# Three norm seams of a two-layer block: the row copy of a modulation group placed later, and some modulation on VectorE

### What does this kernel compute?

```python
def modulate(h, shift, scale):
    return h * (1 + scale) + shift

def _layer(x, xc, rows, cols, mod_lat, mod_ctx, lp, last):
    sh1, sc1, gt1, sh2, sc2, gt2 = jnp.split(mod_lat, 6, axis=-1)
    csh1, csc1, cgt1, csh2, csc2, cgt2 = jnp.split(mod_ctx, 6, axis=-1)
    p_l = modulate(rms_norm(x, lp['g_norm1']), sh1, sc1) @ lp['w_in']
    p_c = modulate(rms_norm(xc, lp['g_norm1']), csh1, csc1) @ lp['w_in']
    ...
    x = x + gt1 * _merge((oa[0], ob[0], oc[0], od[0]), g_l, lp['w_branch'], lp['w_out'])
    x = x + gt2 * _mlp(modulate(rms_norm(x, lp['g_norm2']), sh2, sc2), lp['w_mlp1'], lp['w_mlp2'])
    if last:
        return x, None
    ...

# mod = silu(c) @ w_ada[l] + b_ada[l], 6 * 1024 values for each layer; all of it in float32
```

### Which lines change?

The late groups make their row copy one step later, and the plan leaves 12 instead of 8 steps of the following stage ahead of the group's end, so that on ScalarE the copy comes after the modulation and after the evacuation of the first panel; the transpose follows after four steps of the second panel. At the norm2 seam of layer 0 and at the norm1 seam of layer 1, VectorE modulates the latent half of tiles 0, 3 and 6 right after it has scaled the tile, and ScalarE only the context half of these. At the norm2 seam of layer 1, where there is only the latent half, VectorE modulates tiles 3 and 6 and ScalarE skips them. TensorE waits for either engine's semaphore by tile.

```diff
-                e.wait_ge(ready.h, ready.at(k + 1))
+                ready.wait(e, k)
...
+    class Ready:
+        def __init__(self, name, tiles, skipped):
+            self.tiles, self.skipped = tiles, skipped
+            self.act, self.dve = sem(name + "_ready", KT - len(skipped)), sem(name + "_shared", len(tiles))
+
+        def wait(self, e, k):
+            if k not in self.skipped:
+                e.wait_ge(self.act.h, self.act.at(k + 1 - sum(t < k for t in self.skipped)))
+            if k in self.tiles:
+                e.wait_ge(self.dve.h, self.dve.at(self.tiles.index(k) + 1))
...
# stage_ada, act
-                yield from idle(3)
+                yield from idle(4 if late else 3)
                 ps = rows.arrived(e, row_of(n))
                 nc.scalar.activation(ada_rows[:, g % 2, :], ps[:, :P], ACT.Copy).then_inc(rows.freed(row_of(n)), 1)
-                yield
-                yield
+                yield from idle(1 if late else 2)
...
# stage_scale, dve, for each tile k
+                if share and k in share[0].tiles:
+                    ready, of, which = share
+                    e.wait_ge(scaled.h, scaled.at(k + 1))
+                    nc.vector.tensor_scalar(h[:, k, mid], h[:, k, mid], sc_h[:, of, which, k, 1:2],
+                                            mod[:, of, (24 if which else 0) + k, 1:2], ALU.mult, ALU.add).then_inc(ready.dve.h, 1)
...
# stage_modulate, act, for each tile k
                 e.wait_ge(scaled.h, scaled.at(k + 1))
+                if k in ready.skipped:
+                    continue
                 for s, seg in ((0, slice(0, CTX)), (1, mid)):
-                    if seg.start >= tok.start:
+                    if seg.start >= tok.start and not (s and k in ready.tiles):
...
# layer: behind the first norm of a layer, and behind norm2
-        place(stage, 8)
+        place(stage, 12 if behind else 8)
         for late in behind:
             place(late)
...
-            return stage_ada(1, [g], (f"row_{bank}", [bank]), (f"turn_{bank}", [bank]))
+            return stage_ada(1, [g], (f"row_{bank}", [bank]), (f"turn_{bank}", [bank]), late=True)
...
+        ready = Ready("norm", (0, 3, 6) if l == 0 else (3, 6), () if l == 0 else (3, 6))
...
-        place(stage, 8)
+        place(stage, 12)
...
-            place(stage, 16)
+            place(stage, 12)
...
+            ready = Ready("norm", (0, 3, 6), ())
```

More of the change, by code:

```diff
@@ L496, in stage_start, with stage_ada @@
         return Stage("start", 1, pe=pe, act=act, dve=dve, pool=pool)
-    def stage_ada(l, groups, rows=None, turned=None):
+    def stage_ada(l, groups, rows=None, turned=None, late=False):
         if rows is None:
@@ L602, in stage_squares, with stage_scale @@
         return Stage(name, 2, pe=pe, act=act, dve=dve)
-    def stage_scale(name, l, tok, bank, sums_full, final=False):
+    def stage_scale(name, l, tok, bank, sums_full, final=False, share=None):
         n = tok.stop - tok.start
@@ L636, in dve, with stage_modulate @@
                     nc.vector.tensor_tensor(h[:, k, tok], x[:, k, tok], psum[:, bank, :n], ALU.mult).then_inc(scaled.h, 1)
+                if share and k in share[0].tiles:
[3 more added lines that the diff above has]
+                                            mod[:, of, (24 if which else 0) + k, 1:2], ALU.mult, ALU.add).then_inc(ready.dve.h, 1)
             yield
         return Stage(name + "_scale", 2, pe=pe, act=act, dve=dve), scaled
-    def stage_modulate(name, l, which, tok, scaled):
-        ready = sem("norm_ready", KT)
+    def stage_modulate(name, l, which, tok, scaled, ready):
         def act(e):
@@ L653, in act @@
                                                  scale=sc_h[:, l, which, k, s:s + 1])
-                p.then_inc(ready.h, 1)
+                p.then_inc(ready.act.h, 1)
             yield
-        return Stage(name + "_modulate", 1, act=act), ready
+        return Stage(name + "_modulate", 1, act=act)
     def stage_attention(kind, l, q_of, k_of, v_of, out, bias, prob, probT, begin):
@@ L2036, in build @@
     place(first)
-    stage, ready = stage_modulate("norm1_0", 0, 0, full_row, scaled)
+    ready = Ready("norm", (), ())
+    stage = stage_modulate("norm1_0", 0, 0, full_row, scaled, ready)
     place(stage)
@@ L2046, in layer @@
         b_stage, begin_b, up_done = stage_b(l, at, loadable)
-        place(stage, 8)
+        place(stage, 12 if behind else 8)
         for late in behind:
             place(late)
-        place(stage, 40)
+        place(stage, 36 if behind else 40)
         for _ in range(2):
@@ L2143, in late_group @@
         def late_group(g, bank):
-            return stage_ada(1, [g], (f"row_{bank}", [bank]), (f"turn_{bank}", [bank]))
+            return stage_ada(1, [g], (f"row_{bank}", [bank]), (f"turn_{bank}", [bank]), late=True)
         behind = [late_group(8 if l == 0 else 11, 7)]
         place(behind[0], 1)
-        norm, scaled = stage_scale(f"norm2_{l}", l, tok, 6, sums)
+        ready = Ready("norm", (0, 3, 6) if l == 0 else (3, 6), () if l == 0 else (3, 6))
+        norm, scaled = stage_scale(f"norm2_{l}", l, tok, 6, sums, share=(ready, l, 1))
         place(norm)
@@ L2151, in layer @@
             place(stage, 4 - stage.placed)
-        norm, ready = stage_modulate(f"norm2_{l}", l, 1, tok, scaled)
+        norm = stage_modulate(f"norm2_{l}", l, 1, tok, scaled, ready)
         place(norm)
         stage, sums, loadable = stage_mlp(l, tok, at["hid"], at["relu"], ready, at["rstd"])
-        place(stage, 8)
+        place(stage, 12)
         for late in behind:
@@ L2164, in layer @@
             place(behind[0], 1)
-            norm, scaled = stage_scale("norm1_1", 1, full_row, 6, sums)
+            ready = Ready("norm", (0, 3, 6), ())
+            norm, scaled = stage_scale("norm1_1", 1, full_row, 6, sums, share=(ready, 1, 0))
             place(norm)
             place(behind[0], 3)
-            norm, ready = stage_modulate("norm1_1", 1, 0, full_row, scaled)
+            norm = stage_modulate("norm1_1", 1, 0, full_row, scaled, ready)
         else:
```

### What did one profiled run look like?

The page is one execution under the profiler, slowest core; times in us unless marked ns, Lnnn a source line. Parts: engine busy times, 40 slices in busy tenths (PEclk is TensorE's granted clock), DMA queues, the critical chain, the costliest instruction groups (busy, mean ns, idle before and its releaser), DMA issues.

```text
span 2493.0 us, 48205 instructions
## 1 busy us (share of the span) xinstructions
PE 2425.6 (97%) x21704; PEld 1475.6 (59%) x21704; DVE 818.2 (33%) x1729; ACT 600.4 (24%) x1245; POOL 82.8 (3%) x87
## 2 busy tenths in 40 slices
PE   6999999999999999999999999999999999999998
PEld 3554564455555554444444444655757667888887
DVE  2452334253554542121110001433354657421101
ACT  3253323132223311020000001343233333211100
POOL 0000000000100100000000000000000110000000
PEclk9999999999999999999999999999999999999999
DMA  7101111223231434223222223303122112245443
GB/s 288 59 18 68 52 51 51 94 86 132 83 137 65 147 108 161 76 100 103 76 77 79 79 78 121 112 29 108 60 77 71 62 61 70 71 143 169 153 153 108
DMA packets 64396, 238.92 MB, mean 96 GB/s; under 512 B 7008, under 2 KB 8048, under 8 KB 63424
## 3 DMA queue, kind: packets, MB, share of 16 engines
q1 hardware_dynamic: 61824, 220.23, 26.1%
q0 software_dynamic: 2368, 15.61, 1.7%
HBM read 234.76 MB, written 1.05 MB: 95 GB/s over the span
## 4 chain that ended last, share of the span: by engine, by line
PE 94%; DVE 2%; ACT 1%; issue 1%; DMA 1%; SPq 0%; DVEq 0%; ACTq 0%
PE psum L420 92%; PE psum L702 2%; DMA arena<-panels 1%; SPq L2223 0%; DVE arena L1151 0%; ACT arena L744 0%; DVE arena L1422 0%; DVE arena L1424 0%; DVE arena L1407 0%; DVE arena L1718 0%; ACT normed L652 0%; ACT arena L754 0%; DVE arena L1685 0%; DVE arena L1671 0%; DVE softmax_stats L719 0%
## 5 line engine op out<-in xcount | busy, mean ns | idle before, releaser
L420 PE MATMUL psum<-normed,panel_ring 128*128 128x512 f32 (+1 forms) x3136 | 1135.1, 512 | 9.2 <-ACT normed L652 6.1
L420 PEld LDWEIGHTS psum<-normed,panel_ring 128*128 128x128 f32 x3136 | 579.1, 190 | 448.4 <-issue 395.7
L420 PE MATMUL psum<-arena,panel_ring 128*128 128x512 f32 (+1 forms) x1792 | 597.6, 489 | 0.0
L420 PE MATMUL psum<-arena 64*64 64x64 f32 (+6 forms) x13528 | 493.7, 247 | 19.5 <-issue 9.0
L420 PEld LDWEIGHTS psum<-arena 64*64 64x64 f32 (+3 forms) x13528 | 334.5, 137 | 233.0 <-issue 179.1
L420 PEld LDWEIGHTS psum<-arena,panel_ring 128*128 128x128 f32 x1792 | 335.9, 190 | 229.1 <-issue 205.3
L719 DVE TENSOR_REDUCE softmax_stats<-psum 128x1 f32<-128x512 f32 (+1 forms) x144 | 83.7, 600 | 172.6 <-PE psum L420 171.4
L744 ACT ACTIVATE arena<-psum,softmax_stats 128x512 f32<-128x512 f32 (+1 forms) x144 | 87.9, 614 | 211.0 <-PE psum L702 102.3
L1916 DVE TENSOR_TENSOR arena<-arena 128x512 f32<-128x512 f32 (+1 forms) x64 | 35.8, 559 | 298.1 <-ACT arena L1903 298.1
L1792 DVE SCALAR_TENSOR_TENSOR arena<-psum,modulation,arena 128x256 f32<-128x256 f32 x24 | 10.9, 481 | 304.8 <-PE psum L420 304.8
L1903 ACT ACTIVATE arena<-psum 128x512 f32<-128x512 f32 (+1 forms) x64 | 31.5, 492 | 292.7 <-PE psum L420 292.7
(11 more groups left out here) (166 smaller groups left out, 1278.9 us busy)
## 6 DMA issues: line engine op xcount, KB each, us to landing
panel_ring<-panels SPq DMA_DIRECT2D x398, 512.0 KB, 3.5
arena<-panels SPq DMA_DIRECT2D x16, 512.0 KB, 14.7
arena<-small_b POOLq DMA_DIRECT2D x2, 2176.0 KB, 9.7
arena<-bias_d POOLq DMA_DIRECT2D x2, 2048.0 KB, 9.6
arena<-x_t SPq DMA_DIRECT2D x2, 1024.0 KB, 7.3
arena<-x_t POOLq DMA_DIRECT2D x1, 2048.0 KB, 14.3
arena<-const_r POOLq DMA_DIRECT2D x2, 800.0 KB, 6.3
arena<-small_c POOLq DMA_DIRECT2D x2, 768.0 KB, 4.5
```

Of the source, the lines that this page charges most:

```text
L420: return nc.tensor.matmul(out, lhsT, rhs, start=start, stop=stop, skip_group_check=check)
```

### How long did it take before?

| what | value |
|---|---|
| median of 3 runs | 2490.64 us (2489.87 to 2491.21) |
| the profiled execution | 2494.77 us, span 2493.0 us |
| TensorE busy | 2425.6 us, 97% |
| VectorE busy | 818.2 us, 33% |
| ScalarE busy | 600.4 us, 24% |
| granted TensorE clock, mean | 0.993 of full speed |
| share of the chain that ended last: products of L420 | 92% |
| all waits of TensorE's products for the modulation (L652) | 6.1 us in 4 |

### What did the forecast say?

The prediction took TensorE, busy 97% of the span, to set the time, with savings only at three seams: 2.7 + 1.7 + 1.5 = 5.9 us, from 2490.6 to 2484.8 us, range 2483.0 to 2487.2.

### Did it help?

The kernel needs nearly the same time, 0.21% less.

The kernel after the change takes 2488.75 us, the median of 20 runs (2484.81 to 2492.58). Twenty runs of the kernel before, the three of the table among them, have a median of 2494.33 us (2489.87 to 2498.46). The ratio is 0.9979, with a 95% interval of 0.9971 to 0.9986: 5.2 us less (2494.33 x 0.0021); the two medians themselves lie 5.6 us apart. The profiled execution took 2490.53 us with a span of 2488.7 us.

What follows compares the result with a forecast made beforehand.

Steps and rivals of the forecast that it cites:

- TensorE's idle time at the three seams: Where a panel's products wait for ScalarE's modulated tiles: the change acts only there, and TensorE's idle time is what counts.
- predicted gain of 5.9 us: Whole kernel: the savings at the three seams, 2.7 + 1.7 + 1.5, with nothing charged for the late copy.
- the first wide seam (norm2 of layer 0): First norm2 seam: TensorE runs at its own pace from 1101.8, saving all of 1.74 + 1.0, about 2.7 us.
- the norm1 seam of layer 1 saves 1.7 us: Norm1 seam, layer 1: idle 1.54 + 1.0, but tile 1 makes TensorE wait about half a microsecond twice; about 1.7 saved.
- the last seam 1.5: Last norm2 seam, 256 columns: up to 1.6 us to save, ScalarE doing six tiles instead of eight; taken as 1.5.
- a half costs VectorE 0.25 to 0.35 us: VectorE's extra modulation halves at the seams: each costs about 0.25 to 0.35 us, estimated from a 443 ns whole-width tensor_scalar.
- the late copy is covered by four panel steps: Row copy after the first panel's evacuation: four panel steps (1.8 us) cover it before its transpose; nothing charged.
- the time goes from 2490.6 to 2484.8: Whole kernel: forecast time 2484.8 us, range 2483.0 to 2487.2; faster by over 0.2% given 0.70.

### Why the kernel became faster, and why the predicted time was too low

The main cause: at three norm seams ScalarE's modulation set when TensorE could take up the next panel, by a late start and by a slow pace, and the change eases both. From VectorE's first scaling product to the next panel's first evacuation, with the row products (the late group's 48 products, whose row ScalarE copies) at full clock, the second wide seam, of 512 columns, goes from 10.93 to 9.35 us, the first from about 11.1 (an estimate: no trace of the kernel before has it at full clock, but with the copy in front it took 0.18 to 0.19 us more than the second at the same clock) to 9.35, and the last one from 6.56 to 5.11: about 4.8 us in all (1.75 + 1.58 + 1.45). The two parts overlap. With only the copy put behind the modulation the seams took 10.00, 9.98 and 5.34 us, with only the halves given to VectorE 9.98, 9.80 and 6.25; at a wide seam either alone leaves the other's limit standing, and at the last seam the copy's place brings most. In the total time only the copy's place is clear of noise by itself (ratio 0.998, interval 0.9972 to 0.9989; the halves alone 0.9989, 0.9977 to 1.0001), and the whole change is not told apart from it (0.9979); that the halves add to it rests on the seam stretches.

To this comes what a low clock no longer costs. Before, ScalarE's row copy waited for TensorE's row products; where these ran at a granted clock of about half (1.2 GHz), the wide stretch took 12.03 to 12.36 us instead of 10.93 to 11.1. With the copy behind, it took 10.00 us at half clock and 9.98 at full clock. Two traces of the kernel before show three of four wide seams so delayed, about 1.7 us an execution in the mean (0.9, and 1.3 + 1.2, over two). With the 4.8 that makes 6.5 us, an estimate from two traces, and a high one if the whole change loses a little at half clock, which no trace of it shows in full. It lies within the interval of the measured gain of 5.2 us (ratio 0.9979, interval 0.9971 to 0.9986, so 3.5 to 7.2).

Point by point:

- That TensorE's idle time at the three seams is what counts, and that both parts of the change reduce it: right, as the two parts run alone show. The predicted gain of 5.9 us is close to the measured 5.2, in part by luck: its largest term held the low clock of one execution.
- That the first wide seam (norm2 of layer 0) saves all of TensorE's 1.74 us of idle time and 1.0 of ScalarE's pace, 2.7: this term was mis-sized. The trace lost 2.68 us there (12.03 to 9.35), but about 0.9 of it was the low clock of that one execution (0.61 over the row products), which the prediction took for a property of the seam. At full clock the term is about 1.75, by the estimate above, because the row products then end sooner and TensorE waits for tile 1, of which ScalarE still modulates both halves: its second product started 1.43 us after its first (1100.51 to 1101.94), where its own pace is 0.87 (6.95 us for eight tiles).
- That the norm1 seam of layer 1 saves 1.7 us and the last seam 1.5: 1.58 and 1.45 at full clock. In the pair of traces the norm1 seam gained only 0.33 us from root to evacuation, since the trace of after met the low clock there.
- That a half costs VectorE 0.25 to 0.35 us: too low. The half is busy 0.412 us and the next product starts 0.32 us after it (1099.76 to 1100.08), but the half also waits until its own tile is scaled. Two scaling products with a half between them start 1.05 us apart (1099.03 to 1100.08), and 0.60 without (4.87 us for eight, each of 0.69), so a half costs 0.45. The 443 ns that the estimate went by were a mean over two widths: a tensor_scalar of 128x512 with one per-partition operand took 486 ns, one of 128x256 took 358. The error cost little: the wide seams still came to 9.35 us, and at the last ScalarE waited 0.18 and 0.35 us for VectorE's tiles.
- That the late copy is covered by four panel steps and costs nothing: right. TensorE's transposes waited 2.9 us in six for ScalarE's copies before, and 2.9 in six after.
- That the time goes from 2490.6 to 2484.8, within 2483.0 to 2487.2: this step failed, and it is the one that put the time out of the range. The gain was taken off a median of three runs, 2490.64 us, while twenty runs have 2494.33: 3.7 of the 3.95 us by which 2488.75 exceeds 2484.8. The profiled execution, at 2494.77 us, already lay 3.6 above the highest of the three. The range was 4.2 us wide, where runs of the kernel before alone spread over 8.6.

Much of that spread goes with the clock. Of the twenty runs after the change, the six with a mean granted clock of 0.993 or 0.994 took 2489.37 to 2492.58 us, and of the five with 0.997 or more four took 2485.87 to 2487.84 and one 2490.53. In the traces, the stretch from the root to the scaling at the same norm1 seam, with the same 28 products, was granted 1.00 in one execution of the kernel before and 0.50 in another. The Trainium skill, "TensorE: Matmul & The Clock Gate", Part 1, says of a kernel's start that how many products fall into the half-rate state varies from run to run of one kernel. The traces here show the same in the middle of the kernel.

### What carries over to other kernels?

An engine that stands between two others should not put work that waits for a third in front of what it can already do: the copy cost its place, and also handed on the slow clock of the engine it waited for. Before the idle time of a seam is counted as savable, read the granted clock of that stretch, and compare it with a seam of the same shape. When a change is worth a few microseconds in two thousand, compare the same stretch in the traces, and take the range of the total from the spread of the runs and not from three of them.

### What did the runs show of the hardware that had not been expected?

TensorE's clock falls to about half in the middle of a kernel that keeps it 97% busy. At the two wide seams it did so where TensorE had just worked through products of two columns with waits between them, and not in every execution; it also fell elsewhere, as between 606 and 612 us of the first trace of the kernel before (granted 0.50 to 0.58). The 48 row products took 1.52 us at full clock and 2.79 at half, and the 8 spreading products 1.16 and 2.08. A tensor_scalar of 128x256 f32 with two per-partition operands was busy 412 ns on VectorE and the next product started 0.32 us after it; with the wait for its own tile it set that product back by 0.45 us.
